# A transformer layer on 8 cores: MLP scale and shift as columns, and MLP up begun by token halves

**Profile.** One profiled execution on the slowest core, in us unless ns is written; L12 is line 12 of the kernel. 1 busy time (PEld: TensorE's weight loads), 2 busy tenths in 40 slices (PEclk: granted clock), 3 DMA queues, 4 the chain that ended last, 5 costly groups with the idle time before them and its releaser, 6 DMA issues.

```text
span 536.2 us, 6623 instructions; the slowest of 8 cores (527.6 to 536.2 us)
## 1 busy us (share of the span) xinstructions
PE 423.3 (79%) x2219; PEld 197.5 (37%) x2219; DVE 223.7 (42%) x302; ACT 216.3 (40%) x399; POOL 82.7 (15%) x78
## 2 busy tenths in 40 slices
PE   0302799568878577787993599999999899999994
PEld 0302544413323232333451244444444344444441
DVE  0310565953583375572599534433443011111111
ACT  3800558424756935853577333333333011111111
POOL 0420032965604004021001000000000000000000
PEclk9965899969959685855997599999999999999998
DMA  7999999301299981847687900099970221211120
GB/s 216 274 158 172 177 202 189 101 1 15 40 138 163 246 166 39 140 79 182 134 236 156 227 10 1 1 153 167 164 144 0 79 78 69 80 67 68 75 76 39
DMA packets 14528, 63.30 MB, mean 118 GB/s; under 512 B 2432, under 2 KB 5024, under 8 KB 9888
## 3 DMA queue, kind: packets, MB, share of 16 engines
q0 software_dynamic: 5728, 35.88, 40.7%
q1 hardware_dynamic: 8768, 27.01, 15.1%
HBM read 89.31 MB, written 9.45 MB: 184 GB/s over the span
## 4 chain that ended last, share of the span: by engine, by line
PE 61%; DMA 12%; DVE 12%; issue 7%; POOL 3%; ACT 3%; SPq 0%; DVEq 0%; ACTq 0%; POOLq 0%
PE ps L479 21%; PE ps L491 21%; PE ps L308 8%; DMA XB<-mod_w_p 6%; DMA XA<-mod_w_p 3%; DMA RF<-x_p 3%; PE ps L344 3%; PE ps L273 3%; PE ps L464 2%; DVE XA L818 2%; DVE STG L805 1%; PE ps L359 1%; POOL XA L857 1%; PE ps L336 1%; DVE XB L735 1%
## 5 line engine op out<-in xcount | busy, mean ns | idle before, releaser
L491 PE MATMUL ps<-XB,XA 128*128 128x512 bf16 x512 | 110.7, 379 | 2.0 <-DVE XA L829 2.0
L829 DVE TENSOR_TENSOR XA<-STG 128x512 bf16<-128x512 f32 x64 | 44.3, 693 | 71.3 <-ACT STG L633 71.3
L491 PEld LDWEIGHTS ps<-XB,XA 128*128 128x128 bf16 x512 | 50.0, 98 | 62.6 <-issue 2.4
L633 ACT ACTIVATE STG<-ps 128x512 f32<-128x512 f32 x64 | 38.2, 597 | 74.3 <-PE ps L479 73.4
L479 PE MATMUL ps<-RC,RD 128*128 128x512 bf16 x256 | 55.6, 379 | 0.0
L344 PE MATMUL ps<-XA,XB 64*128 64x512 bf16 x76 | 36.4, 487 | 21.6 <-ACT XB L500 11.7
L835 DVE SCALAR_TENSOR_TENSOR STG<-ps,stat,RF 128x1024 f32<-128x1024 f32 x8 | 10.3, 1284 | 94.8 <-ACT stat L645 94.8
L308 PE MATMUL ps<-RC,XA 128*128 128x512 bf16 x208 | 48.5, 388 | 1.4 <-DVE RC L759 1.2
L641 ACT ACTIVATE STG<-ps 128x1024 bf16<-128x1024 f32 x8 | 8.2, 1024 | 100.1 <-PE ps L491 100.1
L479 PEld LDWEIGHTS ps<-RC,RD 128*128 128x128 bf16 x256 | 25.1, 98 | 30.2
L464 PE MATMUL ps<-XA,RD 128*128 128x512 bf16 x128 | 30.4, 399 | 1.3 <-ACT HB L599 1.2
(11 more groups left out here) (152 smaller groups left out, 541.0 us busy)
## 6 DMA issues: line engine op xcount, KB each, us to landing
XB<-w_down_p POOLq DMA_DIRECT2D x8, 1024.0 KB, 21.7
XA<-mod_w_p POOLq DMA_DIRECT2D x7, 1024.0 KB, 18.3
XB<-mod_w_p POOLq DMA_DIRECT2D x4, 1024.0 KB, 21.6
RD<-w_up_p POOLq DMA_DIRECT2D x4, 1024.0 KB, 16.6
STG<-x_scratch SPq DMA_DIRECT2D x8, 512.0 KB, 3.2
y<-STG SPq DMA_DIRECT2D x8, 512.0 KB, 2.6
STG<-x_p SPq DMA_DIRECT2D x1, 2048.0 KB, 10.7
RF<-x_p SPq DMA_DIRECT2D x1, 2048.0 KB, 17.2
```

The source lines that it names most:

```text
L491: ins = pe.matmul(PS[t % 4][:, hf * 512:(hf + 1) * 512], lhsT=actT[:, c, t * 128:(t + 1) * 128], rhs=wdn[:, c, hf * 512:(hf + 1) * 512], s ...
L633: act.activation(out=RL[n % 4], in_=bank(n % 8), func=AF.Relu).then_inc(f_relu, 1)
L829: dve.tensor_tensor(out=actT[:, c, th * 512:th * 512 + 512], in0=rl, in1=rl, op=ALU.mult).then_inc(f_act, 1)
```

**Starting point.**

- time, median of 3 runs: 537.8 us (537.51 to 539.14)
- profiled execution: 537.7 us
- its span on the slowest core (5): 536.2 us
- spans of the eight cores: 527.6 to 536.2 us
- TensorE busy: 423.3 us, 79% of the span
- VectorE busy: 223.7 us, 42%
- ScalarE busy: 216.3 us, 40%
- granted clock of TensorE, mean on core 5: 0.876

**Computes.**

```python
m = silu(cvec) @ mod_w + mod_b                       # 6 x 1024 values for a core's tokens
h = rmsnorm(x, g_pre_mix) * (1 + scale1) + shift1
z = h @ w_in                                         # q, k, v, lx, lg
mix = concat([attention(q, k, v), lru(lx) * gelu(lg)]) @ w_out
x = x + gate1 * rmsnorm(mix, g_post_mix)
h2 = rmsnorm(x, g_pre_mlp) * (1 + scale2) + shift2
f = square(relu(h2 @ mlp_w_up)) @ mlp_w_down         # width 4096 in between
y = x + gate2 * rmsnorm(f, g_post_mlp)
```

**Modification.** The pieces 6 to 9 (shift2 and scale2) are made as columns, like those of shift1 and scale1. Their biases and the norm weight `g_pre_mlp` come in the small table `vecs`, and the four transfers that brought them as rows are gone. The stage before MLP up no longer multiplies and adds rows: a tile is only scaled by its norm, in float32 (`dve_xn`), and is transposed as float32 (`pe_xnT`), and the eviction from PSUM applies scale and shift, in turn on ScalarE and VectorE. This is done by halves of the tokens: step q of 0 to 15 is one 128-column block of one half. The output projection has two pairs of banks in place of three, the transposes have the other four banks. The tiles 4 to 7 are scaled in place, behind a wait for their store to scratch. MLP up takes the first three weight pieces for the first token half (12 groups, on four banks), then for the second; the second half's transposes and evictions stand between groups 6 and 9. From piece 3 on the order is as before.

```diff
-UPS = [(4 * pc + cc, th) for pc in range(8) for th in range(2) for cc in range(4)]
+UPS = [(cc, th) for th in range(2) for cc in range(12)] + [(4 * pc + cc, th) for pc in range(3, 8) for th in range(2) for cc in range(4)]
...
-        EU = [STG[:, 0, :], STG[:, 1, :]]
+        XN = [STG[:, 0, :], STG[:, 1, :], RF[:, 1, :], RF[:, 2, :]] + X1[4:8]
...
+        def pe_gemc2(pe, n, b):
+            pe.wait_ge(d_modw[MOD_BUF[n]], 16 * MODW_USE[n])
...
+            for j in range(4):
+                for k in range(8):
+                    ins = pe.matmul(bank(b)[:, j:j + 1], lhsT=wt[:, k, j * 128:(j + 1) * 128], rhs=siluT[:, k:k + 1], start=k == 0, stop=k == 7)
...
+        def pe_out(pe, t):
+            if t >= 2:
+                pe.wait_ge(e_tmp, t - 1)
+            for hf in range(2):
+                for c in range(8):
+                    ins = pe.matmul(PS[t % 2][:, hf * 512:(hf + 1) * 512], lhsT=mixT[:, c, t * 128:(t + 1) * 128], rhs=wout[:, c, hf * 512:(hf + 1) * 512], start=c == 0, stop=c == 7)
...
+        def pe_xnT(pe, q):
+            g, k = q // 8, q % 8
+            if k == 0:
+                pe.wait_ge(e_xn, 4 * g + 4)
+            if q >= 4:
+                done = q - 4
+                pe.wait_ge(e_hD if done % 2 else e_hA, done // 2 + 1)
+            for t in range(4):
+                ins = pe.transpose(out=bank(4 + q % 4)[:, t * 128:(t + 1) * 128], in_=XN[4 * g + t][:, k * 128:(k + 1) * 128], identity=identf[:])
...
+            for t in range(6):
+                pe_out(pe, t)
+            for q in range(4):
+                pe_xnT(pe, q)
+            pe_out(pe, 6)
+            for q in range(4, 8):
+                pe_xnT(pe, q)
+            pe_out(pe, 7)
             for n, (c, th) in enumerate(UPS):
...
                 if n == 0:
-                    pe.wait_ge(e_h2T, 4)
-                    pe.wait_ge(e_tmp, 8)
-                if n == 4:
-                    pe.wait_ge(e_h2T, 8)
-                if n >= 8:
+                    pe.wait_ge(e_hA, 4)
+                    pe.wait_ge(e_hD, 4)
+                if n < 4:
+                    pe.wait_ge(e_tmp, 7 + n // 2)
+                elif n < 12:
+                    pe.wait_ge(f_relu, n - 3)
+                elif n < 16:
+                    pe.wait_ge(e_hA, 8)
+                    pe.wait_ge(e_hD, 8)
+                else:
                     pe.wait_ge(f_relu, n - 7)
...
+                if 6 <= n < 10:
+                    pe_xnT(pe, 2 * n - 4)
+                    pe_xnT(pe, 2 * n - 3)
...
+        def act_h2(act, q):
+            g, k = q // 8, q % 8
+            act.wait_ge(e_tr, q + 1)
+            act.wait_ge(mod_ok, 6)
+            act.activation(out=h2T[:, k, g * 512:(g + 1) * 512], in_=bank(4 + q % 4), func=AF.Identity, scale=modc2[:, 8 + k:9 + k], bias=modc2[:, k:k + 1]).then_inc(e_hA, 1)
...
+            for step in range(NTT + 1):
...
+                if step == 6 or step == 7:
+                    act_h2(act, 4 * step - 24)
+                    act_h2(act, 4 * step - 22)
...
+        def dve_xn(dve, t):
+            dve.wait_ge(e_rstd2, t + 1)
+            if t >= 4:
+                dve.wait_ge(d_x1s[t], 16)
+            dve.tensor_scalar(out=XN[t], in0=X1[t], scalar1=stat[:, 33 + 2 * t:34 + 2 * t], scalar2=None, op0=ALU.mult).then_inc(e_xn, 1)
...
+            for t in range(NTT):
...
+                if 1 <= t < 5:
+                    dve_xn(dve, t - 1)
+                if t == 6 or t == 7:
+                    dve_h2(dve, 4 * t - 23)
+                    dve_h2(dve, 4 * t - 21)
+            for t in range(4, 7):
+                dve_xn(dve, t)
             for n, (c, th) in enumerate(UPS):
...
+                if n == 2:
+                    dve_xn(dve, 7)
+                if 6 <= n < 10:
+                    dve_h2(dve, 2 * n - 3)
...
-            sp.dma_start(out=shift2, in_=modb_d[0:1, 3 * D:4 * D].broadcast_to([128, D])).then_inc(d_gb, 16)
-            sp.dma_start(out=gs2, in_=gvec_d[2:3, :].broadcast_to([128, D])).then_inc(d_gb, 16)
...
-            for n in (8, 9):
-                sp_mbr(sp, n)
```

More of the change, by code:

```diff
@@ L26 @@
 V_GP = 80
[L27 to L35, removed]
+V_MB2 = 88
+V_GM = 104
+NVEC = 112
+V_HC1 = 112
+V_HBR = 120
+V_HBI = 128
+NVEC2 = 136
 MOD_BUF = [0, 1, 2, 3, 4, 5, 6, 5, 6, 5, 6, 5]
 MODW_USE = [1, 1, 1, 1, 1, 1, 1, 2, 2, 3, 3, 4]
-MB_IDX = {4: 0, 5: 1, 8: 2, 9: 3, 10: 4, 11: 5}
+MB_IDX = {4: 0, 5: 1, 10: 2, 11: 3}
 UNITS = []
@@ L216, in build @@
         WUP = [A48, A32, STG23, RDH[0], RDH[1], STG23, RDH[0], RDH[1]]
-        gg1, gs2, shift2, gg2 = (RF[:, i, :] for i in range(4))
-        MOD_DST = {4: gg1, 5: gg1, 6: shift2, 7: shift2, 8: gs2, 9: gs2, 10: gg2, 11: gg2}
+        gg1, gg2 = RF[:, 0, :], RF[:, 3, :]
         ckst = HB[:, 0, :].bitcast(F32)
@@ L478, in tensor_program @@
                 for k in range(8):
-                    ins = pe.matmul(bank(n % 8), lhsT=wt[:, k, (c % 4) * 128:(c % 4) * 128 + 128], rhs=h2T[:, k, th * 512:(th + 1) * 512], start=k == 0, stop=k == 7)
+                    ins = pe.matmul(bank(n % 4 if n < 12 else n % 8), lhsT=wt[:, k, (c % 4) * 128:(c % 4) * 128 + 128], rhs=h2T[:, k, th * 512:(th + 1) * 512], start=k == 0, stop=k == 7)
                 ins.then_inc(f_mm, 1)
+                if 6 <= n < 10:
+                    pe_xnT(pe, 2 * n - 4)
+                    pe_xnT(pe, 2 * n - 3)
@@ L632, in scalar_program @@
                     act.wait_ge(f_act, n - 3)
-                act.activation(out=RL[n % 4], in_=bank(n % 8), func=AF.Relu).then_inc(f_relu, 1)
+                act.activation(out=RL[n % 4], in_=bank(n % 4 if n < 12 else n % 8), func=AF.Relu).then_inc(f_relu, 1)
+                if 6 <= n < 10:
+                    act_h2(act, 2 * n - 4)
             act.wait_ge(f_act, 64)
@@ L738, in dve_lru, with dve_h2 @@
                 dve.tensor_copy(out=fs3, in_=hs.rearrange("p (s n) -> p s n", s=4)[:, :, at:at + 1]).then_inc(fs_ok, 1)
+        def dve_xn(dve, t):
[3 more added lines that the diff above has]
+            dve.tensor_scalar(out=XN[t], in0=X1[t], scalar1=stat[:, 33 + 2 * t:34 + 2 * t], scalar2=None, op0=ALU.mult).then_inc(e_xn, 1)
+        def dve_h2(dve, q):
+            g, k = q // 8, q % 8
+            dve.wait_ge(e_tr, q + 1)
+            dve.tensor_scalar(out=h2T[:, k, g * 512:(g + 1) * 512], in0=bank(4 + q % 4), scalar1=modc2[:, 8 + k:9 + k], scalar2=modc2[:, k:k + 1], op0=ALU.mult, op1=ALU.add).then_inc(e_hD, 1)
         def vector_program(dve):
```

109 lines of the change are left out of this document (48 added, 61 removed).

**Forecast.** On slowest core 5, the attention chain through product 8's wait for its weights, and VectorE before MLP up, were taken as bounds. -3.6 - 0.8 + 0.8 = -3.6 turned 537.7 into 534.1 us, range 531.0 to 539.0.

**Effect.** Faster: a run takes 0.6% less time than it did.

The kernel after takes 534.58 us (median of 8 runs, 533.42 to 536.73), the kernel before 538.47 us (536.34 to 539.41) beside it: a ratio of 0.994, with a 95% interval of 0.992 to 0.996. The forecast was 534.1. The profiled execution of the kernel after took 535.83 us; its slowest core is now core 2, where before it was core 5.

A forecast was written before the change was run, and what follows sets the result against it.

The forecast's parts named there:

- Part 1: Attention stage: products 6 to 9 as columns shorten the chain from product 8 to the gate matmuls by 3.6 us.
- part 2: Attention stage: leaving out four transfers lands weight piece 8 earlier, 0.8 us saved, between 0 and 1.6.
- parts 3 and 4: Output stage and MLP up together: +0.8 us, from 3.4 lost less 2.65 won, between -1.1 and +3.5.
- I cost them at nothing: Attention stage: products 7 and 9 as columns lie beside VectorE and transfers, so they were counted as 0 us.
- counts for nothing: Attention stage: an earlier request for weight piece 8 gains nothing, since it stands behind other requests in the busy time.
- Part 3: Stage before MLP up: scaling and transposing tiles in float32 starts MLP up 2.65 us earlier, at 300.2 against 302.85.
- Part 4: MLP up: 32 float32 transposes of the second half, 0.107 us apart, add 3.4 us, at most 8.7.
- Clock lost in attention: Rival: with product 6 as columns TensorE's clock stays low, product 8 comes 3.1 us late; 537.2 us, no change; chance 0.13.
- The last store: Rival in MLP up: waiting for tile 7's store stops TensorE for 8.8 us if it takes 24.2; 542.9 us; chance 0.09.
- Transposes at their record's length: Rival in MLP up: the 32 transposes cost 8.7 us instead of 3.4; 539.4 us; chance 0.05.
- more: Rival: the full transfer queue gives 1.6 us and projection 7 stays at the full clock; 531.4 us; chance 0.07.
- Nothing won ahead of MLP up: Rival in the output stage: projection 7 runs wholly at the lower clock, +2.7 us; 536.8 us; chance 0.08.

The follow-up runs named there:

- part 1 alone: Kernel before with only products 6 to 9 as columns and their VectorE operations 4 wide; transfers, output stage and MLP up as before: ratio 0.9919, 4.4 us faster.
- parts 3 and 4 alone: Kernel after with products row-wise and all four transfers back, only the output stage's transposes and MLP up's order kept: ratio 1.0058, 3.1 us slower than the kernel before.
- the partial kernels: Kernels holding only some of the change's four parts, timed against the kernel before: ratios 0.9915 to 0.9939, and 1.0058 without the columns and the transfers left out.
- the run with the extra wait: Kernel after, with VectorE's second scan of a channel group held until GpSimd's cast of the next group is done: ratio 0.9921 to the kernel before.

**Why the prediction came out, step by step.**

The number came out at 534.6 for 534.1, and that it came so near is luck: the mechanisms are there, but the sum is not made of what was measured. Part 1 is near its size alone (4.4 for 3.6), part 2 is not (4.6 for 0.8), and together they gave 3.3 where the sum has 4.4; parts 3 and 4, +0.8 in the sum, cost 3.1 alone. On the mean core the four nearly cancel. What the slowest core gained, on which the prediction worked, is that the spread over the cores that piece 8 made is gone.

- *Part 1, 3.6 us.* Right in size behind product 8: 3.64 on the rows of core 2, 3.6 on core 5 with part 1 alone. "I cost them at nothing", said of products 7 and 9, and the 2.6 us that product 6 "gives" as cover, were the miss here: the cast behind product 6 takes 1.9 us more (1.03 to 2.96) and the projection at the lower clock 1.7 more (1.89 to 3.60). Instead of 2.6 us sooner, TensorE comes to product 8 later than on the undisturbed cores of before (74.1 to 74.6 against 71.8 to 72.5). The run with product 6 row-wise gives 1.8 of this back, and shows that product 7 is not free either: the projection behind it then takes 3.25 to 3.59 us for 1.90.
- *That piece 8's request goes out earlier "counts for nothing".* It goes out 1.3 us earlier on core 5 with part 1 alone, and 0.9 of that reached product 8.
- *Part 2, 0.8 us between 0 and 1.6.* This term was mis-sized: 4.6 us alone. The bound was worked out from bytes and rate (0.26 MB at 161 GB/s); what it moved was the landing of piece 8, 18.3 to 14.8 us on core 5. The two transfers of 512 KB could indeed be counted at nothing: on core 5 of before they were issued at 61.51 and 61.99 us and took 18.5 and 20.2, so they had landed some 86 us before piece 8 was asked for (168.00). One bias transfer had landed too (130.93, 5.0 us). That leaves the bias transfer of 143.00, the one that the prediction named. Why its 0.26 MB move piece 8 by 3.5 us and not by 1.6 stays open.
- *The sum.* -3.6 and -0.8 do not add up, as part 1 counted on a wait that part 2 removes. While product 8 waits for piece 8, it does not matter that product 6 as columns brings TensorE there late; without the wait the 2.3 us ahead of product 8 eat most of the 3.0 behind it. The gates of the undisturbed cores of before (88.9 to 89.2) showed what removing the wait brings. They are no floor: with product 6 row-wise the gates come at 86.0 to 87.2.
- *Part 3, MLP up 2.65 us earlier.* Mechanism right, size too large: output 48.8 and 48.5 us in two profiles of the kernel after, 50.4 before, so 1.6 to 1.9; in the first of them 47.9 on the two cores on which projection 7 took 3.62, 48.9 to 49.3 on the others (3.77 to 3.89). The terms on core 2: idle 1.66 (1.7 forecast), 4.34 (4.5), projection 7 3.89 (4.2), then 6.28 (5.96). What is missing there (48.9 us from the first projection to MLP up, 48.1 forecast) is mainly the first six projections, 23.67 for 23.1, and the transposes, 1.99 and 3.71 for 1.7 and 3.4. (The loss at MLP up's start in the kernel before is 2.6 us by its rows, 9.48 less 6.9, not 2.4; the sum holds it equal before and after.)
- *Part 4, 3.4 us.* 0.109 a transpose (0.107 forecast), 3.0 us for MLP up (114.9 to 118.0). The Trainium skill, page "TensorE: Matmul & The Clock Gate", section "Part 4: PE-mode transpose", has about 275 ns for one in bf16; the profile's record of these float32 ones agrees (0.272 to 0.273 at the full clock), the spacing of 0.109 does not, and the spacing decided.
- *The rivals.* "Clock lost in attention" was given 0.13, and its first half is what happened: the clock stayed low through the projection behind product 6. Its price was 1.7 us there. The rest of it did not happen: from 168 to 174 us, a stretch that it priced at 4.4 us, the clock was at 0.93 again on core 2. "The last store" did not decide: its transfer landed in 13.3 us (13.8 in the earlier trace rows), under the 15.4 of the text, and VectorE's wait held only squares. "Transposes at their record's length" and "more" did not occur. "Nothing won ahead of MLP up" did, on single cores of other runs (50.5 and 50.9 us with parts 3 and 4 alone, one of them the slowest core), with projection 7 at 4.7 to 4.9 us.

What stays open: differences below 1 us between the partial kernels (their intervals overlap), why one bias transfer moved piece 8 so far, and what sets the moment at which the clock falls around projection 7.

**What to carry to other kernels.**

Two gains of one stage may be added only if neither leans on the other: a wait that hides what one edit costs may be the wait that the other removes. Read the same stage on a core of the same profile that doesn't have the wait, since it shows what removing it brings, and look at the spread over the cores where the slowest one is the time. Before work is moved behind idle time, ask whether the idle belongs to the order: here two projections moved ahead of the evictions gave 16.9 us (537.47 to 520.6), five times what the change gave. A dense product taken out of a stage is not free time: what ran beside it, and the clock of what follows it, have to be counted.

**What the runs showed of the hardware.**

GpSimd's cast of 128x1024 takes 1.03 us alone and 2.96 when VectorE's scan has started 0.22 us ahead of it (159.25, 159.47); where the cast is ahead by 0.22 (198.25, 198.47), it takes 1.04, and the scan 2.97 instead of 2.34. It looks as if the one that starts second waits for the first (the cast of 2.96 ends 0.84 us behind the scan): the run with the extra wait turned 2.95 into 1.03 on every core. The Trainium skill, page "SBUF — State Buffer", section "Who interferes with whom", says that a VectorE instruction with two inputs in SBUF contends with a GpSimd instruction that reads SBUF, and that the order of issue decides which of the two blocks; the trace agrees in both orders.

The clock in attention: after product 6 row-wise (3.60 us of matmuls with 512 columns) the next projection ran at the full clock, 1.89 us; after the same product as columns (1.02 us) and a wait of 3.08 for the gates, at the lower, 3.60. With the scan held and the wait down to 1.15, it still took 3.46 on core 2. With product 6 row-wise and product 7 as columns, the projection behind product 7 took 3.25 to 3.59.
